# Expert weights in units of 2 MiB and 16 KiB pieces, four-way down products and spreading, and a first gather that arrives turned

### What does this kernel compute?

```python
def moe_ffn(h, ...):                                   # 256 tokens, 32 experts, top 4
    logits = h @ w_router + b_router
    top_vals, top_idx = lax.top_k(logits, TOP_K)
    gates = jax.nn.softmax(top_vals, axis=-1)
    ...
    # for every expert e and the tokens routed to it:
        g = xb @ w_gate[e] + b_gate[e]                 # 1024 -> 1024
        u = xb @ w_up[e] + b_up[e]
        g = jnp.minimum(g, SWIGLU_LIMIT)
        u = jnp.clip(u, -SWIGLU_LIMIT, SWIGLU_LIMIT)
        act = (u + 1.0) * (g * jax.nn.sigmoid(SWIGLU_ALPHA * g))
        y = (act @ w_down[e] + b_down[e]) * gate       # added to the token
```

### What does the change do?

The unit of expert weights becomes 2 MiB: 512 rows, four consecutive rows (16 KiB) to each partition, 6 units to an expert, 11 places in place of 23. The loads during attention and routing are issued at other points. The down products are formed in four quadrants of 256 columns instead of two halves of 512 columns with two partial sums each, and the spreading has four matmuls of 32 rows and 256 columns for each token half. The work on VectorE and ScalarE between the gate and up products and the down products is done in two halves, and the down products wait for each half. The first gather produces the tokens already turned, without the copy on ScalarE and the transposes; the copy of the residual into PSUM and the wait for it move behind the bias tables. At the end, both token halves' final scaling waits for both sums of squares. A few small buffers get their own memory. The core of the diff:

```diff
-UNITS = 12
-RING = 21
-PLACES = RING + 2
-UNIT = 2 * F
+UNITS = 6
+PLACES = 11
+HALF = 2 * F
+UNIT = 4 * F
+ROWS = 4
...
-        ring = sb("ring", [P, RING * UNIT])
-        wout_a = sb("wout_a", [P, KC - 2, D])
-        acc = sb("acc", [P, TC, D])
+        ring = sb("ring", [P, (PLACES - 1) * UNIT])
+        late = sb("late", [P, UNIT])
+        acc = late[:, 0:HALF].rearrange("p (c d) -> p c d", c=TC)
+        wout_first = late[:, HALF:2 * HALF].rearrange("p (k n) -> p k n", n=D)
+        wout_a = sb("wout_a", [P, KC - 4, D])
...
-        sums = [ctx.enter_context(nc.psum_tensor(f"sums{c}", [P, 2 * 512], F32)) for c in range(TC)]
-        banks += [sums[c][:, n * 512:(n + 1) * 512] for c in range(TC) for n in range(2)]
+        four = ctx.enter_context(nc.psum_tensor("sums", [P, 4 * 512], F32))
+        banks += [four[:, n * 512:(n + 1) * 512] for n in range(4)]
+        sums = [four[:, :].rearrange("p (q c n) -> p c q n", q=4, c=TC)[:, c] for c in range(TC)]
...
         def place(n):
-            if n < 16:
+            if n < PLACES - 1:
                 return ring[:, n * UNIT:(n + 1) * UNIT]
-            if n == 16:
-                return wo_flat[:, 0:UNIT]
-            if n < PLACES - 1:
-                return ring[:, (n - 1) * UNIT:n * UNIT]
-            return acc[:, :, :].rearrange("p c d -> p (c d)")
+            return late[:, :]
         def unit(e, u):
             return place((e * UNITS + u) % PLACES)
         def w_in_unit(u):
-            return place(5 + u)
+            return ring[:, (4 + u) * HALF:(5 + u) * HALF]
...
-        w_by_unit = [(w, 2 * j) for j in range(4) for w in (w_gate, w_up)] + [(w_down, 2 * j) for j in range(4)]
+            return b[:, m // ROWS * ROWS * P:(m // ROWS + 1) * ROWS * P]\
+                .rearrange("e (p k) -> e k p", k=ROWS)[:, m % ROWS, :]
+
+        w_by_unit = [(w_gate, 0), (w_up, 0), (w_gate, ROWS), (w_up, ROWS), (w_down, 0), (w_down, ROWS)]
         def load_unit(sp, e, u):
             w, k = w_by_unit[u]
-            sp.dma_start(unit(e, u).rearrange("p (k n) -> p k n", k=2),
-                         w[0, e, k * P:(k + 2) * P, :].rearrange("(p k) n -> p k n", p=P)).then_inc(unit_in[u], 16)
+            sp.dma_start(unit(e, u).rearrange("p (k n) -> p k n", k=ROWS),
+                         w[0, e, k * P:(k + ROWS) * P, :].rearrange("(p k) n -> p k n", p=P)).then_inc(unit_in[u], 16)
...
-            for u in range(5):
-                load_unit(sp, 0, u)
-            for g, (_, _, width, u0) in enumerate(PROJ):
-                sp.wait_ge(proj_done, 2 * g + 2)
-                for j in range(KC * width // UNIT):
-                    e, u = divmod(5 + u0 + j, UNITS)
-                    if e:
-                        sp.wait_ge(unit_in[u], 16 * e)
-                    load_unit(sp, e, u)
-
-            for n, (done, value) in enumerate(((qk_turned, 7), (qk_turned, 7), (oproj_done, 4), (pv_done, len(PAIRS)),
-                                               (oproj_done, 8), (lgT_done, 1), (lgT_done, 1), (sq_done, 8),
-                                               (residual_done, TC))):
-                e, u = divmod(14 + n, UNITS)
-                sp.wait_ge(done, value)
-                if done is residual_done:
-                    sp.wait_ge(xs_done, TC)
-                sp.wait_ge(unit_in[u], 16 * e)
+            def load_early(n, *waits):
+                e, u = divmod(n, UNITS)
+                for done, value in waits:
+                    sp.wait_ge(done, value)
+                if e:
+                    sp.wait_ge(unit_in[u], 16 * e)
                 load_unit(sp, e, u)
+
+            load_early(0)
+            load_early(1)
+            load_early(2, (proj_done, 2))
+            load_early(3, (proj_done, 6))
+            load_early(4, (proj_done, 8))
+            load_early(5, (proj_done, 10))
+            load_early(6, (qk_turned, 7))
+            load_early(7, (pv_done, len(PAIRS)))
+            load_early(8, (oproj_done, 8), (lgT_done, 1))
+            load_early(9, (sq_done, 8))
+            load_early(10, (residual_done, TC), (xs_done, TC))
             sp.wait_ge(tab_ready, 1)
...
-            for c in range(TC):
-                act.activation(sums[c][:, :], acc[:, c, :], ACT.Copy).then_inc(residual_done, 1)
             act.wait_ge(biases_done, 1)
             act.wait_ge(sq_done, 8)
-            act.dma_start(bd, b_down[0].rearrange("e (j n) -> e j n", j=2)).then_inc(bd_in, 16)
             for j in range(2):
                 last = act.activation(bias_e.rearrange("p e (m j h) -> p j h m e", j=2, h=2)[:, j],
                                       banks[3][:, j * FC * E:(j + 1) * FC * E].rearrange("p (h m e) -> p h m e", h=2, e=E),
                                       ACT.Copy)
             last.then_inc(bias_ready, 1)
+            for c in range(TC):
+                act.activation(sums[c], in_quarters(acc[:, c, :]), ACT.Copy).then_inc(residual_done, 1)
+            act.dma_start(bd, b_down[0].rearrange("e (j n) -> e j n", j=2)).then_inc(bd_in, 16)
+
             def rows_out(n):
                 act.wait_ge(gathered, n)
-                act.activation(in_twos_out(xrow), in_twos(banks[X_BANK][:, 0:256]), ACT.Copy).then_inc(xrow_ready, 1)
+                act.activation(by_row_out(xrow), by_row(banks[X_BANK][:, :]), ACT.Copy).then_inc(xrow_ready, 1)
             act.activation(blank[:, :], nv0[:, :], ACT.Sigmoid)
-            rows_out(1)
             act.wait_ge(tab_ready, 1)
             passes = act.value_load(tab[0:1, E:1 + E], min_val=1, max_val=MAX_PASSES)
             def one_pass(p):
-                act.wait_ge(unit_used[7], p + 1)
-                act.activation(in_twos_out(gurow), in_twos(banks[ROWS_BANK][:, :]), ACT.Copy).then_inc(gurow_ready, 1)
+                act.wait_ge(unit_used[3], p + 1)
+                act.activation(by_row_out(gurow), by_row(banks[ROWS_BANK][:, :]), ACT.Copy).then_inc(gurow_ready, 1)
                 rows_out(p + 2)
-                act.wait_ge(gate_clamped, p + 1)
-                act.activation(sg, g_part, ACT.Sigmoid, scale=ALPHA).then_inc(sig_ready, 1)
+                for h in range(2):
+                    act.wait_ge(gate_clamped, 2 * p + 1 + h)
+                    act.activation(sg_half[h], g_half[h], ACT.Sigmoid, scale=ALPHA).then_inc(sig_ready, 1)
                 act.wait_ge(G_turned, p + 1)
-                act.activation(GT, banks[Y_BANK][:, 0:SEQ], ACT.Copy).then_inc(GT_ready, 1)
+                act.activation(GT, banks[ROWS_BANK][:, 0:SEQ], ACT.Copy).then_inc(GT_ready, 1)
                 act.wait_ge(unit_used[UNITS - 1], p + 1)
-                act.activation(yrows, banks[Y_BANK][:, :], ACT.Copy).then_inc(yrows_ready, 1)
+                act.activation(yrows, banks[Y_BANK][:, 0:256], ACT.Copy).then_inc(yrows_ready, 1)
...
             def gather(n):
                 pe.wait_ge(S_ready, n)
                 for c in range(TC):
-                    for q in range(4):
-                        last = pe.matmul(banks[X_BANK][q * SLOTS:(q + 1) * SLOTS, 0:256], S[:, c, :],
-                                         xs[:, c, q * 256:(q + 1) * 256], start=(c == 0), stop=(c == TC - 1))
+                    for j in range(2):
+                        q = 2 * c + j
+                        last = pe.matmul(banks[X_BANK][q * SLOTS:(q + 1) * SLOTS, :], S[:, c, :],
+                                         xs[:, c, j * 512:(j + 1) * 512], start=True, stop=True)
                 last.then_inc(gathered, 1)
-            gather(1)
+            def gather_turned():
+
+                pe.wait_ge(S_ready, 1)
+                for kk in range(ROWS):
+                    for j in range(2):
+                        at = (2 * kk + j) * SLOTS
+                        for c in range(TC):
+                            last = pe.matmul(banks[X_BANK][:, at:at + SLOTS],
+                                             xs[:, c, j * 512:(j + 1) * 512]
+                                             .rearrange("t (p k) -> t k p", k=ROWS)[:, kk, :],
+                                             S[:, c, :], start=(c == 0), stop=(c == TC - 1))
+                last.then_inc(gathered, 1)
+
+            gather_turned()
...
             def turn_x(n):
-                pe.wait_ge(xrow_ready, n)
-                for m in range(2):
-                    last = pe.transpose(banks[X_BANK][:, 256 + m * P:256 + (m + 1) * P], xrow[:, m * P:(m + 1) * P], ident)
+                pe.wait_ge(xrow_ready, n - 1)
+                for kk in range(ROWS):
+                    last = pe.matmul(banks[X_BANK][:, kk * 2 * SLOTS:(kk + 1) * 2 * SLOTS], xrow[:, kk * P:(kk + 1) * P],
+                                     fold_two, start=True, stop=True)
                 last.then_inc(xrow_turned, 1)
...
-            def downs(e):
-
-                for j in range(4):
-                    u = 8 + j
+            def downs(p, e):
+
+                for j in range(2):
+                    u = 4 + j
                     pe.wait_ge(unit_in[u], 16 * e + 16)
```

(158 more changed lines are left out.)

83 lines of the change are left out of this document (43 added, 40 removed).

### What does the profiler show before the change?

The page is one execution under the profiler, slowest core; times in us unless marked ns, Lnnn a source line. Parts: engine busy times, 40 slices in busy tenths (PEclk is TensorE's granted clock), DMA queues, the critical chain, the costliest instruction groups (busy, mean ns, idle before and its releaser), DMA issues.

```text
span 1075.8 us, 17043 instructions
## 1 busy us (share of the span) xinstructions
PE 903.3 (84%) x6751; PEld 353.7 (33%) x6751; DVE 229.6 (21%) x670; ACT 164.7 (15%) x370; POOL 15.1 (1%) x38
## 2 busy tenths in 40 slices
PE   7999989999997996656689999999788566666996
PEld 4555443333332331112133333333232122111332
DVE  3245532221221220011112221222111111011221
ACT  1224331111110110000011111111011000000111
POOL 1200000000000000000000000000000000000000
PEclk9999989999999997889799999999899888778999
DMA  9973269999999999999999999999999999999995
GB/s 322 408 327 157 89 237 423 421 407 421 421 421 422 421 421 421 421 421 420 422 422 420 422 422 420 422 419 422 421 422 420 422 422 420 422 420 422 421 420 240
DMA packets 64382, 421.18 MB, mean 392 GB/s; under 512 B 8012, under 2 KB 9192, under 8 KB 15176
## 3 DMA queue, kind: packets, MB, share of 16 engines
q1 hardware_dynamic: 62656, 419.80, 94.5%
q10 hardware_dynamic: 1672, 0.62, 0.3%
HBM read 419.35 MB, written 1.05 MB: 391 GB/s over the span
## 4 chain that ended last, share of the span: by engine, by line
PE 38%; DMA 28%; SPq 25%; DVE 5%; issue 2%; ACT 2%; DVEq 0%; POOL 0%; ACTq 0%
SPq L391 25%; PE bank L922 15%; DMA ring<-w_up 12%; PE bank L938 8%; DMA ring<-w_gate 8%; DMA ring<-w_down 5%; PE bank L699 4%; DMA wout_a<-w_up 3%; PE sums L699 2%; PE bank L868 2%; DVE wout_a L1277 1%; PE bank L772 1%; PE sums L772 1%; PE bank L951 1%; DVE wout_a L1286 1%
## 5 line engine op out<-in xcount | busy, mean ns | idle before, releaser
L922 PE MATMUL bank<-ring,wout_a 128*32 128x512 f32 x2808 | 395.2, 661 | 120.8 <-DMA ring<-w_up 110.8
L922 PEld LDWEIGHTS bank<-ring,wout_a 128*32 128x32 f32 x2808 | 113.8, 117 | 367.4 <-issue 366.6
L938 PE MATMUL bank<-ring,wout_a 128*32 128x512 f32 x1408 | 165.0, 595 | 20.0 <-DVE wout_a L1289 13.0
L1277 DVE TENSOR_TENSOR wout_a<-bank,qT_a 128x512 f32<-128x512 f32 x48 | 33.2, 692 | 694.4 <-PE bank L951 694.4
L636 ACT ACTIVATE wout_a<-bank 128x512 f32<-128x512 f32 x48 | 28.7, 597 | 496.4 <-PE bank L922 496.4
L968 PE MATMUL sums<-wout_a 64*128 64x512 f32 x392 | 97.4, 615 | 0.8 <-ACT wout_a L643 0.8
L938 PEld LDWEIGHTS bank<-ring,wout_a 128*32 128x32 f32 x1408 | 47.5, 109 | 106.3 <-issue 62.5
L643 ACT ACTIVATE wout_a<-bank 128x512 f32<-128x512 f32 x48 | 28.7, 597 | 192.1 <-PE bank L938 192.1
L868 PE MATMUL bank<-xs,wout_a 128*32 128x256 f32 x784 | 56.3, 401 | 0.0
L968 PEld LDWEIGHTS sums<-wout_a 64*128 64x128 f32 x392 | 33.8, 186 | 32.8 <-issue 32.8
L922 PE MATMUL bank<-wout_a 128*32 128x512 f32 x152 | 40.9, 662 | 4.4 <-DMA ring<-w_up 4.4
(11 more groups left out here) (191 smaller groups left out, 515.7 us busy)
## 6 DMA issues: line engine op xcount, KB each, us to landing
ring<-w_gate SPq DMA_DIRECT2D x118, 1024.0 KB, 26.5
ring<-w_up SPq DMA_DIRECT2D x117, 1024.0 KB, 26.6
ring<-w_down SPq DMA_DIRECT2D x117, 1024.0 KB, 26.4
ring<-w_in SPq DMA_DIRECT2D x9, 1024.0 KB, 14.3
acc<-w_down SPq DMA_DIRECT2D x7, 1024.0 KB, 26.9
wout_a<-w_gate SPq DMA_DIRECT2D x6, 1024.0 KB, 25.1
wout_a<-w_up SPq DMA_DIRECT2D x6, 1024.0 KB, 26.1
acc<-w_up SPq DMA_DIRECT2D x5, 1024.0 KB, 26.3
```

The costliest lines, as they stand in the source:

```text
L922: last = pe.matmul(banks[ROWS_BANK][q * SLOTS:(q + 1) * SLOTS, :], x_k, unit(e, 2 * j + side)[:, at:at + 512], start=(k == 0), stop=(k == ...
L938: last = pe.matmul(banks[Y_BANK][q * SLOTS:(q + 1) * SLOTS, :], act_t[:, act_at(k):act_at(k) + SLOTS], unit(e, u)[:, at:at + 512], start=( ...
L1277: dve.tensor_tensor(gu.rearrange("p (b s) -> p b s", s=SLOTS), banks[TURNED_BANK][:, :].rearrange("p (b s) -> p b s", s=SLOTS), bias_e[:, ...
```

### How long did it take before?

| | |
|---|---|
| median of 3 runs (range) | 1081.26 us (1079.02 to 1084.11) |
| the profiled execution: its time, its span | 1078.32 us, 1075.8 us |
| PE, DVE, ACT busy | 84%, 21%, 15% |
| bytes moved, mean rate over the span | 421.18 MB, 392 GB/s |
| DMA issues of 1024 KB, from issue to landing, median | about 26.5 us |
| granted TensorE clock, mean | 0.935 |

### What did the forecast say?

From about 160 us the kernel was taken to be bound by the stream of expert weights. Minus 8 us for rate plus 4 for losses gave about 1076 to 1077 from 1081.3; 1074.5 was taken, range 1064 to 1085.

### Did it help?

Run time stayed within half a per cent, up by 0.26%.

The changed kernel takes 1083.39 us (median of 20 runs, 1080.06 to 1085.43). The kernel before takes 1081.84 us (median of 20 runs, 1078.40 to 1084.11) beside it. The ratio is 1.0026 with a 95% interval of 1.0017 to 1.0035; the plain quotient of the two medians is 1.0014. This document compares by the ratios, which have intervals. The forecast was 1074.5 us and faster. The change is slower by a quarter of a per cent. The profiled execution of after took 1082.74 us, its span is 1080.6 us.

The account below looks back on a forecast made before the run.

Parts of the forecast that it names:

- The plus 4: Whole kernel: the losses at the start, in the coarser ring and at the end, set against minus 8 us.
- a shorter pass: Expert passes: the chain in two halves, about 1 us of a 14.8 us pass, only makes TensorE wait longer for weights.
- The line through 2 KiB pieces (387 GB/s) and 8 KiB pieces (421): Expert weight stream: 9 ns on each piece, so about 427 GB/s for 16 KiB, 13 us on roughly 386 MB.
- the discount: Stream rate: about two thirds of 13 us counted, 8 us, as the 387 is from a busier stretch.
- net 1 to 2 us worse: Stream's start: 3 MiB less loses 7.5 us; earlier unbroken stream and missing 3.3 us hole give back about 6.
- an unbroken stream and an earlier first pass: Stream's start: units keep the queue busy until about 158 us, and the first pass has freed more by then.
- in early bursts: Weight ring: a coarser ring can also run dry there, another 1 us.
- The two halves: Expert pass: splitting its chain is worth about 1 us of 14.8 us.
- About 1 us worse: Kernel's end: half of the down products follow the last landing, not a quarter, and both squares precede the scaling.
- minus 8: Stream rate: 8 us gained by the larger pieces, about two thirds of 13 us.
- the full rate gain: Stream rate: all 13 us gained instead of 8, which would give 1072 us.
- The case in which 16 KiB pieces move no faster and the coarse ring leaves holes: Expert stream, holes where experts have several passes: about 1088 us; slower by over 0.5% was given 0.15.

### Why was the prediction wrong?

The main cause: the stream of expert weights did get faster, from 421 to 428 GB/s, by its 16 KiB pieces. That is worth 12.5 us: with 8 KiB pieces in the same 2 MiB units the kernel took 1.0142 of the time of before, against 1.0026. The rest of the change cost 15.4 us, where the prediction had added up 4; most of it is idle time of the stream, because the ring's places come free later. The plus 4 is the term of the prediction's sum that failed, mostly by its steps on the start and on later holes. With the down biases added ahead of expert 12 instead of in the middle of a row of passes that TensorE bounds, and the first gather done as in all later passes, the ratio is 0.9954, 7.8 us less than the changed kernel. All times in us between two kernels are differences of such ratios, good to 2 or 3 us.

**What bounds it.** The prediction said that the kernel is bound by the stream and that a shorter pass brings nothing. The first half holds. The second misled: TensorE is off the path only while its places come free in time. In the row of passes at 550 to 690 us it was busy 137 of 140 us before, and the stream stayed full by a margin that the 421 GB/s does not show.

**The rate.** The line through 2 KiB pieces (387 GB/s) and 8 KiB pieces (421) forecast 427 GB/s, and 427 to 428 was measured. The 13 us that follow from it were discounted to 8; the term measured 12.5 us, so the discount was wrong by 4.5 us. Over 16 engines 8 KiB take 311 ns at 421 GB/s and 16 KiB 612 ns at 428, which again leaves about 10 ns a piece. The Trainium skill, in "DMA: Bandwidth & Descriptors", section "Where 436 GB/s comes from", puts the ceiling at 435 GB/s; the traces agree, no slice of 27 us in these runs being above 432.

**The start.** The step that said "net 1 to 2 us worse" failed: by 180 us the changed kernel had moved 3.4 MB less than the one before, 8 us at 421 GB/s. The step charged the weights that are missing at 140 us (3 MiB, counted by issues; by landings 2.0 MB were missing) and gave most of them back by an unbroken stream and an earlier first pass. Neither came. In both kernels the ring stood full before the first pass gave a place back: SyncE's queue issued nothing from 147.41 to 157.44 us before, and from 148.54 to 163.02 us after. So what is missing at 140 us is made up by about 160, and two other things count. The ring holds 22 MiB and not 23, which is 1.05 MB. The first place comes free 5.6 us later, which is 2.35 MB at 421 GB/s; together this is the 3.4 MB. Of the 5.6 us, 3.4 are the later first pass (157.17 us and not 153.73): the turned gather, which the prediction did not price, is 32 matmuls with a full weight load each instead of 16 with narrow ones, 7.64 us instead of 1.93. The other 2.1 are the coarser unit: its first place is done with after 32 matmuls (5.78 us) and not after 16 (3.64 us). This account is worked out from the two traces. A run shows one part of it: with the gather as in later passes the first pass began at 154.67 us, the stream was 2.4 MB behind at 180 us, and the kernel took 2.5 us less (ratio 1.0003).

**Holes later on.** The prediction gave a coarse ring 1 us, "in early bursts". The largest hole was not early: 302 GB/s at 640 to 660 us, 2.4 MB or 5.7 us, behind the down biases ahead of expert 16. These had become 16 matmuls of 256 columns instead of 8 of 512, with a wait ahead of them and one behind: 0.5, 4.55 and 1.09 us, against 3.69 us in all. The gate and up products behind them took 9.01 us instead of 6.87, at a granted clock of 0.59 over 625 to 630 us. So one pass took 22.5 us where its neighbours took 14.2, 8.3 us more; before, the same place cost 3.7. Of the added 4.6 us the waits are 1.6 and the lower clock 3.0 (0.8 in the biases, 2.1 in the products). The doubled matmuls are nothing: at full clock the 16 took 3.72 us. With the biases ahead of expert 12, where TensorE waits for weights anyway, the window moved 427 GB/s and the kernel took 1077.73 us, 5.1 us less by the ratios (0.9979 against 1.0026). The same edit to the kernel before changed nothing outside the noise (0.9993, 0.9979 to 1.0007): there the stall of 3.7 us left no hole. The prediction had no term for this stall.

**The shorter pass.** The two halves were said to be worth about 1 us of 14.8; the pass went to 14.2 us, 0.6. It did not save the stream: two experts with three passes still cost a small hole each (410 GB/s at 360 to 380 us, 409 at 560 to 600), where the kernel before moved 422.

**The end.** About 1 us worse was right: 11.8 us from the last landing to the end instead of 10.9.

**The sum.** Forecast was minus 8 plus 4, or 1076 to 1077 us; 1074.5 was then taken, between this and the 1072 of the full rate gain. Measured, the rate gave 12.5 us, and the rest of the change took 15.4: 5.1 at the biases, 2.5 at the gather, about 1 at the end, and a remainder of about 7 us that no run took apart. The traces put it at the start, where 2.4 MB (5.7 us) were still missing at 180 us with the gather put back, and at the small holes of the experts with three passes. That the time lay in the range of 1064 to 1085 is luck in part, as two terms missed by 4.5 and by 11 us in opposite directions. The direction was wrong, and the outcome within 0.5% had been given 0.32. The case in which 16 KiB pieces move no faster and the coarse ring leaves holes was priced at 1088 us. Its first half did not happen; the kernel with 8 KiB pieces, which is that case, took 1093.90 us.

Not settled: why the clock fell during the biases; whether a ring of finer places with the same stall would have had the hole; and how much of the start is owed to the smaller ring and how much to the coarser place, which is worked out above and not tried. A weight load of the turned gather took 330 ns, and 333 ns with a packed operand, so the stride of 16 bytes does not make it slow. Most of these loads ran at a granted clock of 0.50; loads of the same form took 141 or 192 ns in the expert loop at 1.00, so the lower clock fits, but no run changed the clock alone.

### What carries over to other kernels?

In a kernel bound by one stream, the busy share of the other engines says little; look for the places where a busy engine frees the stream's buffers, and add up how long each of these may be late before the ring stands full. A coarser place also comes free later, as the first pass has to go through all of it. A faster stream and a smaller or coarser ring all cut that margin, so work that was free in a long row of compute-bound passes, such as a one-off bias, becomes idle time of the stream: put it where the engine waits for data anyway. Count the megabytes moved up to each moment in both traces; the moment where the difference jumps shows where to look for the cause.

### What did the runs show of the hardware?

The larger piece kept its gain at full load: 8 KiB pieces moved 421 GB/s in units of 1 MiB and of 2 MiB alike, 16 KiB pieces in units of 2 MiB 428.

A stride of four float32 in TensorE's stationary operand cost nothing that shows in its loads: 330 ns a load with it, 333 without. The Trainium skill, in "SBUF — State Buffer", section "Door 1: The DMA port swizzle", says that each access that crosses to a new line of 16 bytes pays a penalty; at this stride every element lies in another line, and by that rule the packed loads would have been the shorter ones. Here the measurement decides, for loads most of which ran at a granted clock of 0.50; no run shows them at full clock.

The granted clock fell while TensorE counted as busy: it was 1.00 at 621 to 622 us, 0.66 at 622 to 623 and 0.50 at 623 to 624, with TensorE busy in all three. What ran there were 16 matmuls of 256 columns on 32 rows of the array, begun at 619.56 us behind a wait of 0.5 us. With the biases ahead of expert 12 the same 16 matmuls took 3.72 us at 1.00, and the clock fell only behind them, from 480 to 481 us on, where TensorE was idle. Eight matmuls of 512 columns on 32 rows in 3.69 us, in the kernel before, left it at 1.00.
